# Token norms in front of two residual updates: another order on VectorE, two tiles scaled by ScalarE, and the next norm's sum taken inside the second panel

### What does this kernel compute?

```python
def rms_norm(x, g):
    xf = x.astype(jnp.float32)
    xf = xf * lax.rsqrt(jnp.mean(xf * xf, axis=-1, keepdims=True) + EPS)
    return (xf * g.astype(jnp.float32)).astype(x.dtype)

x = x + rms_norm(jnp.einsum("bse,ed->bsd", mix, w_out[layer]), attn_post_g[layer])   # "n2"
h2 = rms_norm(x, ffn_pre_g[layer])                                                   # "n3"
f = conv_ffn(h2, w_up[layer], conv_w[layer], conv_b[layer], w_down[layer])
x = x + rms_norm(f, ffn_post_g[layer])                                               # "n4"
xn = rms_norm_2(x, norm_g)                                                           # "n5", second layer
z = xn @ w_in
```

### What does the change do?

On VectorE the low part of the next panel (`lo_ahead`) moves ahead of the four evictions. Tile 1 is evicted before tile 0's factor and tile 2 before tile 1's; the factors of tiles 2 and 3 follow the last eviction. The scaled mean of squares no longer waits for the root. For tiles 0 and 1 VectorE writes a single factor per token, ScalarE scales the 128x1024 tile in place with it (0 behind root 1, 1 behind root 2), and TensorE only transposes; tiles 2 and 3 keep their diagonal matrix. In the product that follows, the first two matmuls of `mean_square` move from behind panel 0 into panel 1, behind a quarter of its matmuls (12 of 48).

```diff
@@ -336,7 +336,7 @@
 
         @block.tensor
         def _(pe):
-            def one_panel(p, s, xh=XH, xl=XL, ready=None, chunk_done=None):
+            def one_panel(p, s, xh=XH, xl=XL, ready=None, chunk_done=None, quarter_done=None):
 
                 pe.wait_ge(w_lo, p + 1)
                 if not (isinstance(p, int) and p < 2):
@@ -354,6 +354,8 @@
                     mm = pe.matmul(o, WL[:, s, c, ms], xh[:, c, :], start=False, stop=(c == DC - 1))
                     if chunk_done is not None and m == 1 and c < 2:
                         chunk_done(c)
+                    if quarter_done is not None and (m, c) == (0, 3):
+                        quarter_done()
                 mm.then_inc(panel_done, 1)
 
             def panel_piece(p, piece):
@@ -370,12 +372,13 @@
                 if piece == 7:
                     mm.then_inc(panel_done, 1)
 
-            def gemm(name, xh=XH, xl=XL, ready=None, after={}, chunk_done=None):
+            def gemm(name, xh=XH, xl=XL, ready=None, after={}, chunk_done=None, quarter={}):
 
                 p0, _ = FIRST[name]
-                peeled = 1 + max([-1, *after, 0 if ready else -1, 1 if p0 == 0 else -1])
+                peeled = 1 + max([-1, *after, *quarter, 0 if ready else -1, 1 if p0 == 0 else -1])
                 for k in range(peeled):
-                    one_panel(p0 + k, (p0 + k) % 2, xh, xl, ready if k == 0 else None, chunk_done if k == 0 else None)
+                    one_panel(p0 + k, (p0 + k) % 2, xh, xl, ready if k == 0 else None, chunk_done if k == 0 else None,
+                              quarter.get(k))
                     if k in after:
                         after[k]()
                 pairs(pe, name, lambda p, k, b, i: one_panel(p, (p0 + peeled + b) % 2, xh, xl), peeled)
@@ -408,9 +411,11 @@
 
 
                 acc = once(norm + "_acc")
-                gemm(name, ready=(once(ready), 0),
-                     after={0: lambda: mean_square(norm, [(acc, 1, src[:, 0, :]), (acc, 1, src[:, 1, :])]), **more},
-                     chunk_done=chunk_done)
+                sums = {0: lambda: mean_square(norm, [(acc, 1, src[:, 0, :]), (acc, 1, src[:, 1, :])])}
+                if chunk_done is None:
+                    gemm(name, ready=(once(ready), 0), after={**sums, **more})
+                else:
+                    gemm(name, ready=(once(ready), 0), after=more, chunk_done=chunk_done, quarter={1: sums[0]})
 
             def down_panel(q, k):
 
@@ -437,13 +442,16 @@
                 for t in tiles:
                     o = BANKS[norm][c][:, t * P:(t + 1) * P]
                     src = y[:, t, c * P:(c + 1) * P]
-                    mm = pe.matmul(o, src, DG[:, t, :], start=True, stop=True)
+                    if t < 2:
+                        mm = pe.transpose(o, src, IDN[:])
+                    else:
+                        mm = pe.matmul(o, src, DG[:, t, :], start=True, stop=True)
                 if NB - 1 in tiles:
                     mm.then_inc(once("tok_turned"), 1)
 
             def turn_all(norm, y, last_out):
 
-                pe.wait_ge(once("tok_factor"), 4 * TURN[norm] + 2)
+                pe.wait_ge(once("tok_scaled"), 2 * TURN[norm] + 2)
                 for c in range(4):
                     turn_back(norm, y, c, (0, 1))
                 pe.wait_ge(once("tok_factor"), 4 * TURN[norm] + 3)
@@ -905,6 +913,10 @@
                     act.wait_ge(once("tok_sum"), 8 * TURN[norm] + 5 + t)
                     act.activation(MSR[:, t:t + 1], SSB[:, t:t + 1], ACT.Sqrt, bias=MSV[:, t:t + 1], scale=1.0 / 1024)\
                         .then_inc(once("tok_root"), 1)
+                    if 1 <= t < 3:
+                        act.wait_ge(once("tok_factor"), 4 * TURN[norm] + t)
+                        act.activation(y[:, t - 1, :], y[:, t - 1, :], ACT.Copy, scale=RTK[:, 3 * t - 1:3 * t])\
+                            .then_inc(once("tok_scaled"), 1)
                 hi_ahead(ahead)
 
             def squares(name, dst, src):
@@ -1515,20 +1527,27 @@
             def token_factor(norm, t):
 
 
-                v, r = MSV[:, t:t + 1], [RTK[:, 3 * t + k:3 * t + k + 1] for k in range(3)]
+                r = [RTK[:, 3 * t + k:3 * t + k + 1] for k in range(3)]
+                if t == 0:
+                    dve.wait_ge(once("tok_half"), TURN[norm] + 1)
+                dve.wait_ge(once("tok_sum"), 8 * TURN[norm] + NB + t + 1)
+                step_(dve.scalar_tensor_tensor(out=r[2], in0=SSB[:, t:t + 1], scalar=1.0 / 1024, in1=MSV[:, t:t + 1],
+                                               op0=ALU.mult, op1=ALU.add))
                 dve.wait_ge(once("tok_root"), 4 * TURN[norm] + t + 1)
                 link(dve.reciprocal(r[0], MSR[:, t:t + 1]))
-                link(dve.scalar_tensor_tensor(out=v, in0=SSB[:, t:t + 1], scalar=1.0 / 1024, in1=v,
-                                              op0=ALU.mult, op1=ALU.add))
-                link(dve.scalar_tensor_tensor(out=r[1], in0=r[0], scalar=v, in1=r[0], op0=ALU.mult, op1=ALU.mult))
+                link(dve.scalar_tensor_tensor(out=r[1], in0=r[0], scalar=r[2], in1=r[0], op0=ALU.mult, op1=ALU.mult))
                 link(dve.tensor_scalar(r[1], r[1], -0.5, 1.5, ALU.mult, ALU.add))
-                dve.tensor_scalar(DG[:, t, :], IDN[:], r[0], r[1], ALU.mult, ALU.mult).then_inc(once("tok_factor"), 1)
+                if t < 2:
+                    dve.tensor_tensor(r[2], r[0], r[1], ALU.mult).then_inc(once("tok_factor"), 1)
+                else:
+                    dve.tensor_scalar(DG[:, t, :], IDN[:], r[0], r[1], ALU.mult, ALU.mult).then_inc(once("tok_factor"), 1)
 
             p = FIRST["out1"][0] + 2
             dve.wait_ge(panel_done, p + 1)
             for k in range(2):
                 dve.tensor_tensor(Y4[:, 2 * k:2 * k + 2, 0:S], PG[:, 2 * k:2 * k + 2, :], two(Y1, k), ALU.add)\
                     .then_inc(evac if k else once("y1_out"), 1)
+            lo_ahead(p)
             for t in range(NB):
                 if t < 3:
                     dve.wait_ge(once("y1_tile"), t + 1)
@@ -1536,10 +1555,12 @@
                     dve.wait_ge(panel_done, p + 2)
                 dve.tensor_tensor(Y4[:, t, S:], PX[:, (0, 2, 3)[t], :] if t < 3 else PG[:, 0, :], PROJ[:, 14 + t, :], ALU.add)\
                     .then_inc(once("tok_y") if t < 3 else evac, 1)
-                if t == 0:
+                if t == 1:
                     first_half("n2")
-                    lo_ahead(p)
-                token_factor("n2", t)
+                if t in (1, 2):
+                    token_factor("n2", t - 1)
+            token_factor("n2", 2)
+            token_factor("n2", 3)
 
             def post(norm, cname, new, hi_name, lo_name, gain, ahead):
 
@@ -1654,6 +1675,7 @@
                             dve.tensor_tensor(dst, PX[:, 2 * m:2 * m + 2, :], dst, ALU.add)\
                                 .then_inc(evac if m else once("f_out"), 1 + m)
                     lo((p0 + k) % 2, p0 + k + 3)
+                lo_ahead(p0 + 2)
                 for t in range(NB):
                     if t < 3:
                         dve.wait_ge(once("dn_tile"), 22 + t)
@@ -1661,10 +1683,12 @@
                         dve.wait_ge(panel_done, p0 + 4)
                     dst = F4[:, t, S:]
                     dve.tensor_tensor(dst, PG[:, (t + 2) % NB, :], dst, ALU.add).then_inc(once("tok_y") if t < 3 else evac, 1 + t // 3)
-                    if t == 0:
+                    if t == 1:
                         first_half("n4")
-                        lo_ahead(p0 + 2)
-                    token_factor("n4", t)
+                    if t in (1, 2):
+                        token_factor("n4", t - 1)
+                token_factor("n4", 2)
+                token_factor("n4", 3)
 
             down_out(0)
             up(2)
```

### Where does the old version spend its time?

How to read it: one execution, slowest core, us unless ns; L and a number is a source line. 1 busy time by engine, 2 the same in 40 slices (tenths; PEclk the granted TensorE clock), 3 DMA queues, 4 the chain that set the end, 5 groups by cost and what they waited for, 6 DMA issues and landing times.

```text
span 1386.8 us, 16092 instructions
## 1 busy us (share of the span) xinstructions
PE 1317.0 (95%) x5982; PEld 1031.8 (74%) x5982; DVE 854.3 (62%) x1497; ACT 579.3 (42%) x872; POOL 218.5 (16%) x173
## 2 busy tenths in 40 slices
PE   7999988899999999999999999899799989999996
PEld 6776656788888888888888868687678855658885
DVE  6355753788887388648853612569987256663342
ACT  5345645544333243224422534323564246653321
POOL 2322211000000000000000034220005411114450
PEclk9999999999999999999999999799899999999999
DMA  5211101122232222322223222311122210002411
GB/s 192 91 62 61 61 31 61 61 91 91 98 114 92 91 91 93 115 95 91 91 92 109 97 99 91 123 61 61 61 91 91 92 60 31 31 31 87 156 61 61
DMA packets 17788, 116.52 MB, mean 84 GB/s; under 512 B 1984, under 2 KB 2240, under 8 KB 4544
## 3 DMA queue, kind: packets, MB, share of 16 engines
q1 hardware_dynamic: 16320, 108.35, 22.0%
q10 hardware_dynamic: 1408, 7.37, 1.4%
HBM read 111.52 MB, written 4.19 MB: 83 GB/s over the span
## 4 chain that ended last, share of the span: by engine, by line
PE 80%; DVE 14%; ACT 3%; issue 2%; DMA 0%; DVEq 0%; ACTq 0%; SPq 0%
PE PG L352 16%; PE PG L354 16%; PE PG L353 16%; PE PX L494 4%; PE PX L763 3%; PE PX L429 2%; PE PX L428 2%; PE PX L430 2%; PE PG L429 2%; PE PG L428 2%; PE PG L430 2%; PE PG L792 2%; PE PX L671 1%; DVE WL L1296 1%; PE PX L802 1%
## 5 line engine op out<-in xcount | busy, mean ns | idle before, releaser
L352 PE MATMUL PG<-XH,WH 128*128 128x512 f32 x992 | 392.2, 395 | 14.5 <-DVE WL L1296 9.3
L332 POOL TENSOR_TENSOR WL<-RAW,WH 128x512 fp32r<-128x512 f32 x160 | 215.3, 1376 | 1135.7 <-ACT WH L850 1135.7
L353 PE MATMUL PG<-XL,WH 128*128 128x512 f32 x992 | 387.9, 391 | 0.0
L354 PE MATMUL PG<-XH,WL 128*128 128x512 f32 x992 | 387.7, 391 | 0.0
L850 ACT ACTIVATE WH<-RAW 128x2048 fp32r<-128x2048 f32 x100 | 191.4, 1914 | 374.8 <-PE PG L354 264.3
L352 PEld LDWEIGHTS PG<-XH,WH 128*128 128x128 f32 x992 | 187.4, 189 | 58.4 <-DVE WL L1296 11.9
L353 PEld LDWEIGHTS PG<-XL,WH 128*128 128x128 f32 x992 | 187.5, 189 | 39.9 <-issue 1.4
L354 PEld LDWEIGHTS PG<-XH,WL 128*128 128x128 f32 x992 | 187.3, 189 | 39.3
L1296 DVE TENSOR_TENSOR WL<-RAW,WH 128x2048 fp32r<-128x2048 f32 x60 | 137.2, 2287 | 52.1 <-ACT WH L850 51.9
L1052 ACT ACTIVATE Z<-Z 128x512 f32<-128x512 f32 x32 | 20.3, 633 | 164.7 <-DVE Z L1605 164.7
L1589 DVE TENSOR_TENSOR U<-PG,R 128x1024 f32<-128x1024 f32 x32 | 39.2, 1224 | 53.2 <-PE PG L354 48.5
(11 more groups left out here) (309 smaller groups left out, 2079.0 us busy)
## 6 DMA issues: line engine op xcount, KB each, us to landing
RAW<-panels SPq DMA_DIRECT2D x100, 1024.0 KB, 4.8
x_spill<-XT ACTq DMA_DIRECT2D x1, 2048.0 KB, 7.0
XT<-x_spill ACTq DMA_DIRECT2D x1, 2048.0 KB, 7.8
outT<-SQ SPq DMA_DIRECT2D x4, 512.0 KB, 3.0
XT<-xT ACTq DMA_DIRECT2D x2, 512.0 KB, 6.4
XT<-xT SPq DMA_DIRECT2D x2, 512.0 KB, 9.1
RGW<-rgw ACTq DMA_DIRECT2D x1, 1024.0 KB, 4.8
UK<-uk ACTq DMA_DIRECT2D x1, 512.0 KB, 5.8
```

The lines of the kernel that those rows point to most:

```text
L332: ins = pool.tensor_tensor(WL[:, s].rearrange("p a b -> p (a b)")[:, piece], RAW[:, s, piece], WH[:, s].rearrange("p a b -> p (a b)")[:, p ...
L352: pe.matmul(o, WH[:, s, c, ms], xh[:, c, :], start=(c == 0), stop=False)
L353: pe.matmul(o, WH[:, s, c, ms], xl[:, c, :], start=False, stop=False)
L354: mm = pe.matmul(o, WL[:, s, c, ms], xh[:, c, :], start=False, stop=(c == DC - 1))
```

### How long did it take before?

| what | value |
|---|---|
| time, median of 3 runs | 1391.78 us (1391.68 to 1392.61) |
| the profiled execution, its own time | 1388.91 us |
| its span in the trace | 1386.8 us |
| TensorE busy, share of the span | 1317.0 us, 95% |
| VectorE busy | 854.3 us, 62% |
| ScalarE busy | 579.3 us, 42% |
| TensorE's share of the chain that ended last | 80% (VectorE 14%, ScalarE 3%) |
| granted TensorE clock from 222 to 280 us and from 762 to 806 us | 1.00 |
| four ScalarE squares of 128x1024 | 3.89 us together |
| ScalarE square of 128x512 with its sum | 0.63 us, and 0.19 us to read the sum |

### What was predicted before the run?

The prediction took TensorE to bound the kernel, with waits for VectorE around both token norms. Earlier diagonals (3.8 and 1.5 us) and moved sums (3.3 us) take 8.6 us off 1391.78, giving 1383.2 us, range 1381.2 to 1386.4.

### Did it help?

Run time stayed within half a per cent, down by 0.45%.

| | before | after |
|---|---|---|
| time, median of 7 runs each | 1391.78 us (1388.72 to 1393.18) | 1385.98 us (1381.90 to 1387.29) |
| ratio after / before, 95% interval | | 0.9955 (0.9941 to 0.9969) |
| span of the profiled execution | 1386.8 us | 1379.8 us |
| TensorE busy | 1317.0 us | 1314.1 us |
| share of the chain that ended last: TensorE, VectorE, ScalarE | 80%, 14%, 3% | 84%, 11%, 2% |

The kernel became faster by 0.45%, or 6.3 us (4.3 to 8.2) by the ratio; the two medians lie 5.8 us apart. VectorE gave up three points of the chain and TensorE took four.

A forecast was written before the change was run, and what follows sets the result against it.

The forecast's parts named there:

- The evictions come as tiles finish: VectorE at both token norms: the last eviction starts near 238.9 us (4.1 us earlier) at n2, about 776.95 at n4.
- The diagonals of tile 3, the last one, come 3.8 and 1.5 us earlier: VectorE at n2, behind tile 2's factor: 3.8 us; at n4, behind square, sum, root and four small steps: 1.5 us.
- The residual updates follow the diagonal as before: Behind tile 3's diagonal at both token norms: updates follow it as before, with diagonals 3.8 and 1.5 us earlier.
- ScalarE's two scalings of whole tiles just fit: ScalarE at each token norm: two in-place scalings, about 1.0 us each, fall before the last tile's square.
- Moving the sums of squares for the next norm into the second panel gives 3.3 us and no new wait: Product behind each norm: TensorE's waits of 1.64 and 1.63 us go, covered by 2.7 us of panel 1 matmuls.
- The sum comes off the end: Whole kernel: 3.8 + 1.5 + 3.3 = 8.6 us come off 1391.78 us.
- The way to a slower kernel: Both norms: scalings delay each last root 2.0 us, evictions and sums gain nothing; 1395.7 us; chance of slower 0.02.

### Why was the prediction right on the direction and named too large a gain?

The forecast took 8.6 us off, to 1383.2 us, within 1381.2 to 1386.4; the kernel came to 1385.98 us, near the upper end, 0.9955 (0.9941 to 0.9969) of before, or 6.3 us off (4.3 to 8.2). The main cause of the measured gain is that TensorE waits less for VectorE at the two token norms (228 to 266 us and 766 to 803 us of the trace before). With the sums in their old place the new order and the scaling together shortened the way to the residual updates by 3.66 and 1.10 us in the trace; moving the sums alone gave 1.82 and 1.86 us; the two together gave 9.3 us in both traces of the changed kernel. That the time fell inside the range is partly luck: the terms came to 9.3 us instead of 8.6, and a lower granted clock, which the forecast had not priced, took some 2.5 us back.

- **The evictions come as tiles finish**, since VectorE no longer runs the former tile's loop through ScalarE first. Right. The forecast put the last eviction 10.92 and 10.86 us behind the end of the product's third panel; it came 10.91 us (237.38 - 226.47) and 10.95 us (769.62 - 758.67) behind it. Before it was 15.00 and 12.50 us.
- **The diagonals of tile 3, the last one, come 3.8 and 1.5 us earlier.** Nearly: 4.3 us (its start 17.64 us behind the third panel before, 13.35 after) and 1.7 us (15.13 and 13.40).
- **"The residual updates follow the diagonal as before."** This step failed. The update gained 3.65 and 1.10 us, 0.6 us less than the diagonal at each place, because TensorE, now kept busy with the tiles ahead, reached tile 3's products 0.8 us after its diagonal was done. When a producer gets faster, the queue of work that its lateness had spread out is what ends last. At the first place this error and the one on the diagonal nearly cancelled (3.65 against 3.8), which is luck.
- **ScalarE's two scalings of whole tiles just fit.** Nearly: they took 1.14 to 1.15 us, not 1.0, and TensorE waited 0.19 us for the second at each place. That cost nothing, for TensorE then waited 0.46 and 0.53 us more for tile 2's diagonal. What the forecast gave no price at all is what the scalings buy. A transpose of a float32 tile is one record on TensorE and a product with the diagonal two, about 0.11 us each. With all four tiles through diagonals, in the new order and with the sums moved, the two places were 1.7 us longer: 0.46 us at each update and 0.39 and 0.43 us behind it. The Trainium skill ("TensorE: Matmul & The Clock Gate", "Terms") names a transpose mode that is 4 times faster for float32; beside the product that it replaces here, this trace shows twice, and the measurement decides. Its section "Part 4: PE-mode transpose" gives about 275 ns for one 128x128 bf16 transpose inside a kernel. The trace has 270 to 273 ns for most of the float32 ones, near that, but also 275 ns for a record of the product with the diagonal, and ends of matmuls are modelled; the 0.11 us between starts is what counts here.
- **Moving the sums of squares for the next norm into the second panel gives 3.3 us and no new wait.** The mechanism was right and the size low: 3.7 us alone, 4.5 with the scaling. The waits of 1.64 and 1.63 us for VectorE's squares went, the third panel kept 1.25 us in hand (forecast 1.2), and the product's first panel, shorter by some 0.4 us through the transposes, which with the sums in their old place only lengthened the wait from 1.64 to 2.06 us, now counts. This is the one interaction of the two parts: 4.7 + 3.7 = 8.4 us apart, 9.3 together.
- **The sum comes off the end.** This step missed most: 9.3 us were gained at the two places, while the median fell by 5.8 us. What went missing goes with the granted clock. Among 50 runs of the kernel before and 12 of the changed one, those with the same mean clock differ by 8.6 to 9.8 us (at 0.978, medians of 1393.4 us in 26 runs and 1384.8 us in 2), but the changed kernel had 0.9772 on average and the kernel before 0.9791, and the changed kernel's own runs were 1.3 us longer for each 0.001 (1382.0 us at 0.979, 1387.1 at 0.975). By that, an estimate from these runs, the lower clock took some 2.5 us back, and the mean times are 7.4 us apart, which the 4.3 to 8.2 us of the seven runs hold. (Five more runs gave 0.9935, 0.9922 to 0.9949, which holds even the 9.3 us.) In the traces the low clock that differs lies mainly in the two attention stages, ahead of the first place and in the second layer, in code that the change doesn't touch: the late one took 137.7 us in both traces of the changed kernel and 133.8 and 136.2 us in the two of the kernel before, the first one 66.9 us at a clock of 0.95 and up to 71.8 at 0.88. Why the changed kernel gets a lower clock stays open; with a delay that let the second layer start later again, the late stage took 136.0 us, between the two. The forecast should have put the spread of these stages into its range and not only the errors of its terms.
- **The way to a slower kernel**, ScalarE as the chain, did not come: taking the scalings out made the places longer. (Its own sum is 1391.78 + 4.0 = 1395.8 us, not 1395.7.)

### What carries over to other kernels?

When one engine handles tiles in a loop of "evict, wait for another engine's result, finish", put the next tile's eviction in front of the wait; then look at the consumer, since what it could not start earlier it must now do in one piece. Price both parts of a change together where one shortens work ahead of a wait: the shortening is worth nothing until the wait goes (0 us here with the sums in place, 0.8 us with them moved). And where a kernel has stages in which the clock dips, compare traces stage by stage, since a gain that repeats to 0.1 us can sit under a spread of several us in the whole time.

### What did the runs show of the hardware that was not expected?

- In one execution after another the even stretches repeat almost exactly (the 21st to the 62nd weight panel took 445.98 or 445.99 us in all eight traces, at a clock of 1.00), while the attention stages vary by 3.9 us (133.8 to 137.7) and 4.9 us (66.9 to 71.8), with a mean granted clock of 0.94 to 0.97 and of 0.88 to 0.95, between the levels of 1.2 and 2.4 GHz. The Trainium skill says of the clock ("TensorE: Matmul & The Clock Gate", "What's actually happening") that the number of slow matmuls at the start of one and the same kernel differs from run to run; two traces of the unchanged kernel before, 133.8 and 136.2 us in one stage, show the like in the middle of a kernel.
- An idle stretch of 5.83 us of TensorE cost 2.4 us more than itself: matmuls came back 0.43 us apart, with a granted clock of 0.50 from 785 to 790 us. In the kernel before, whose longest idle stretch there was 1.63 us, the clock was 1.00 in every window from 762 to 806 us.
- A dependent chain of one-column VectorE writes ran at 0.124 us a step (46 in 5.71 us, in front of the delayed update), while the steps of the factor, with arithmetic, stand about 0.2 us apart.
